# SSM stage of a streaming encoder step: dense tables, 64x64 TensorE tiles, re-laid inputs and outputs

**Profile.** One profiled execution on the slowest core, in us unless ns is written; L12 is line 12 of the kernel. 1 busy time (PEld: TensorE's weight loads), 2 busy tenths in 40 slices (PEclk: granted clock), 3 DMA queues, 4 the chain that ended last, 5 costly groups with the idle time before them and its releaser, 6 DMA issues.

```text
span 1172.1 us, 21575 instructions
## 1 busy us (share of the span) xinstructions
PE 1156.2 (99%) x8872; PEld 1066.2 (91%) x8872; DVE 735.2 (63%) x1191; ACT 563.4 (48%) x1050; POOL 291.1 (25%) x246
## 2 busy tenths in 40 slices
PE   9999999999999999999999999999999999999997
PEld 8999999999878999998889998889889889989986
DVE  5455988787686644555484453485869528635845
ACT  6555554553487833325474323354326506613632
POOL 1079999884011000000000000000034014113203
PEclk9999999999999999999999999999999999999999
DMA  9451323434300625335267212214323232241252
GB/s 218 130 145 42 92 81 108 125 115 133 99 2 11 187 86 153 104 110 189 91 214 233 74 36 91 90 37 162 106 57 109 90 90 73 90 127 50 60 179 82
DMA packets 147362, 125.04 MB, mean 107 GB/s; under 512 B 12000, under 2 KB 121504, under 8 KB 146944
## 3 DMA queue, kind: packets, MB, share of 16 engines
q1 hardware_dynamic: 132176, 109.74, 31.3%
q10 hardware_dynamic: 15088, 13.92, 3.9%
HBM read 109.02 MB, written 14.75 MB: 106 GB/s over the span
## 4 chain that ended last, share of the span: by engine, by line
PE 84%; DVE 8%; ACT 3%; POOL 2%; issue 2%; DMA 1%; DVEq 0%; ACTq 0%; POOLq 0%
PE gp L2297 30%; PE gp L2663 13%; PE sp L2663 13%; PE gp L2740 3%; DVE wL L2141 3%; PE gp L2567 3%; PE gp L2976 3%; PE sp L2976 2%; PE gp L2929 2%; PE sp L2415 1%; PE sp L2427 1%; PE sp L2895 1%; ACT sc L1168 1%; PE sp L2567 1%; DVE fL L2148 1%
## 5 line engine op out<-in xcount | busy, mean ns | idle before, releaser
L1570 DVE TENSOR_TENSOR wL<-wraw,wH 128x1024 fp32r<-128x1024 f32 x140 | 178.8, 1278 | 178.5 <-ACT wH L922 176.2
L922 ACT ACTIVATE wH<-wraw 128x1024 fp32r<-128x1024 f32 x140 | 147.5, 1054 | 243.7 <-issue 51.3
L869 POOL TENSOR_TENSOR comb<-wraw 128x512 f32<-128x512 f32 x12 | 16.2, 1348 | 650.7 <-DMA wraw<-in_w_ff 584.7
L2297 PE MATMUL gp<-aH,wH 128*128 128x288 f32 (+2 forms) x800 | 175.1, 301 | 0.0
L2297 PE MATMUL gp<-aH,wL 128*128 128x288 f32 (+2 forms) x800 | 171.4, 296 | 0.0
L2297 PE MATMUL gp<-aL,wH 128*128 128x288 f32 (+2 forms) x800 | 171.2, 296 | 0.0
L2297 PEld LDWEIGHTS gp<-aH,wH 128*128 128x128 f32 x800 | 129.3, 189 | 4.0 <-issue 1.7
L2297 PEld LDWEIGHTS gp<-aL,wH 128*128 128x128 f32 x800 | 129.8, 189 | 0.0
L2297 PEld LDWEIGHTS gp<-aH,wL 128*128 128x128 f32 x800 | 129.8, 189 | 0.0
L2663 PE MATMUL gp<-wH,fH 128*128 128x512 f32 x208 | 81.3, 391 | 0.0
L2663 PE MATMUL gp<-wL,fH 128*128 128x512 f32 x208 | 81.0, 390 | 0.0
(11 more groups left out here) (525 smaller groups left out, 2934.0 us busy)
## 6 DMA issues: line engine op xcount, KB each, us to landing
wraw<-in_w_ff SPq DMA_DIRECT2D x64, 512.0 KB, 4.3
wraw<-in_w_in SPq DMA_DIRECT2D x36, 512.0 KB, 4.0
gates_scratch<-sq ACTq DMA_DIRECT2D x16, 288.0 KB, 2.1
gate<-gates_scratch SPq DMA_DIRECT2D x16, 288.0 KB, 4.3
wraw<-in_p_att SPq DMA_DIRECT2D x8, 512.0 KB, 4.4
wraw<-in_w_glu SPq DMA_DIRECT2D x8, 512.0 KB, 4.1
wraw<-in_p_ssm SPq DMA_DIRECT2D x8, 512.0 KB, 3.9
wraw<-in_w_out SPq DMA_DIRECT2D x8, 512.0 KB, 4.0
```

Source lines behind the costliest of these rows:

```text
L869: g.tensor_tensor(block("T3"), rb[:, 4:8, :], rb[:, 0:4, :], ALU.subtract).then_inc(comb_ready, 1)
L922: s_.activation(wH[s][:], wraw[w][:], ACT.Copy).then_inc(wh_done, 1)
L1570: v.tensor_tensor(wL[s][:], wraw[w][:], wH[s][:], ALU.subtract).then_inc(wl_done, 1)
L2297: last = mm(gp[:, b + h, 0:n], w[:, k, :], y[:, k, c0:c0 + n], start=(k == 0 and w is wH[s] and y is xh), stop=(k == KT - 1 and w is wL[s]))
```

**Old kernel.**

- median of 3 runs: 1176.34 us (1175.06 to 1176.59)
- span of the profiled execution: 1172.1 us
- PE busy: 1156.2 us, 99% of the span
- PEld / DVE / ACT / POOL busy: 91% / 63% / 48% / 25%
- granted TensorE clock: 0.9 or more of full speed in all 40 slices
- chain that ended last, by engine: PE 84%, DVE 8%, ACT 3%, POOL 2%, issue 2%, DMA 1%

**Task.**

```python
z = h @ lp['w_in']
u, q, k, v, g_s, g_a = jnp.split(z, [OFF_Q, OFF_K, OFF_V, OFF_GS, OFF_GA], axis=-1)
...
bu_re = jnp.einsum('blgk,gpk->blgp', ug, bbar_re)      # inputs into states
bu_im = jnp.einsum('blgk,gpk->blgp', ug, bbar_im)
...
_, _, s_re, s_im = lax.associative_scan(scan_combine, (a_re, a_im, bu_re, bu_im), axis=1)
y = (jnp.einsum('blgp,gkp->blgk', s_re, c_re) - jnp.einsum('blgp,gkp->blgk', s_im, c_im))
...
y_ssm = jax.nn.gelu(y_ssm + lp['ssm_d'] * u32)
y_ssm = (y_ssm * jax.nn.sigmoid(y_ssm @ lp['w_glu'])).astype(x.dtype)
```

**Modification.**

- The tables of the two groups of a pair are kept without zeros (16 columns in place of 32). `table` transposes four 128x128 blocks in place of eight; ScalarE spreads the one time step needed for the local kernel into the zero-padded `xm`.
- `inputs`, `from_states` and `from_inputs` use tiles of 64x64, four positions of the array in turn. Their inputs come from `u2`, a copy with times on partitions, double-buffered and loaded by SyncE.
- Outputs come out with times on partitions too. ScalarE copies them to `ysb` and stores them, SyncE loads them back into `z` by channel. The skip D*u, added by VectorE before, is a small product on the local kernel's diagonal.
- The spread of the local kernel (eight transfers a step) is issued by SyncE, in a fixed place between weight loads. The loop of weight loads is unrolled for it.

```diff
+            def xm_copy(m):  # ScalarE
+                act.wait_ge(x_tab, 2 * m + 2)
+                for h in range(2):
+                    r = slice(64 * h, 64 * h + 64)
+                    last = s_.activation(xm[r, :, :, 16 * h:16 * h + 16]..., xd[r, :, :, :, SB - 1, :]..., ACT.Copy)
+                last.then_inc(xm_cp, 1)
...
+            def y_copy(m):  # ScalarE
+                act.wait_ge(y_ps, m + 1)
...
+                s_.activation(ysb[:], y_slot, ACT.Copy).then_inc(y_evac, 1)
+                act.wait_ge(y_evac, m + 2)
+                act.dma_start(y_away[m], ysb[:].rearrange("p w c -> p (w c)")).then_inc(y_stored, 16)
...
             def ssm_step(m):  # ScalarE
                 for i, t in enumerate(SSM_SLABS[m]):
+                    if i == 1 and m:
+                        y_copy(m - 1)
                     split_h(t + AHEAD, t + AHEAD)
                     if i == 1:
+                        xm_copy(m + 1)
                         if m < 6:
                             products(m + 2)
                         xt_copy(m + 1)
...
-                        turned_loads(m)
                         store_toep(m + 1)
...
             # SyncE
-            with sp.Fori(5, 18) as i:
-                for j in range(2):
-                    load_w(2 * i + j, j, w_of["w_in"][:, :, ds(256 * i + j * P, P)])
+            for t in range(10, 36):
+                load_w(t, t % 2, w_of["w_in"][:, :, t * P:(t + 1) * P])
...
+                if t >= 20 and (t - 17) % 3 == 0:
+                    m = (t - 17) // 3
+                    sp.wait_ge(y_ps, m)
+                    inputs_by_time(m + 1)
+                    turned_loads(m)
+                    outputs_by_channel(m - 1)
...
             def table(m):  # TensorE
...
+                pe.wait_ge(xm_cp, m + 1)
                 for c in range(2):
-                    for q in range(SB):
-                        i = SB * c + q
-                        tr(sp_[:, i // 2, (i % 2) * P:(i % 2 + 1) * P], xm[:, c, q].rearrange("p j k -> p (j k)"), ident[:])
+                    for jj in range(2):
+                        tr(sp_[:, 2 * c + jj, 0:P], xd[:, c, jj].rearrange("p b s k -> p (b s k)"), ident[:])
...
             def inputs(m):
...
                 for c in range(2):
-                    for q in range(SB):
-                        for j in range(PB):
-                            r = slice(32 * j, 32 * j + 32)
-                            last = mm(sp_[:, j, c * NB:(c + 1) * NB], xt[r, c, q, :], z[r, m, q * NB:(q + 1) * NB],
-                                      start=(q == 0), stop=(q == SB - 1), tile_position=(32 * j, 0))
+                    for jj in range(2):
+                        for b in range(2):
+                            for g in range(2):
+                                r, o = slice(64 * b, 64 * b + 64), slice(64 * g, 64 * g + 64)
+                                last = mm(sp_[o, 2 * b + jj, c * NB:(c + 1) * NB], xt[r, c, jj, o], u2[m % 2][r, 2 * jj + g, :],
+                                          start=True, stop=True, tile_position=(64 * b, 64 * g))
...
             def from_states(m, first):
-                for q in range(SB):
-                    for c in range(2):
-                        for j in range(PB):
-                            last = mm(y(q, j), zm[m % 3][:, c, j, q + 1, :], hs[:, c, j, 0:NB], start=(c == 0 and first),
-                                      stop=(c == 1 and not first), tile_position=(0, 32 * j))
+                if first:
+                    states_of(m, True, MIXED).then_inc(y_mixed, 1)
+                    return states_of(m, True, SAME)
+                states_of(m, False, SAME)
+                pe.wait_ge(y_mixed, m + 1)
+                return states_of(m, False, MIXED)
```

More of the change, by code:

```diff
@@ L158, in build @@
         pw = nxt("pw", [P, 2, 5, PAIRS])
-        xm = nxt("xm", [P, 2, SB, PB, 32])
-        zm = [nxt("zm0", [P, 2, PB, SB + 1, 32])]
+        xd = nxt("xd", [P, 2, 2, 2, SB, 16])
+        xm = nxt("xm", [P, 2, PB, 32])
+        zm = [nxt("zm0", [P, 2, PB, SB + 1, 16])]
         gmix = at(S0 + 4096, "gmix", [P, D])
         dz = at(off[0], "dz", [P, 32, PAIRS])
-        xt = nxt("xt", [P, 2, SB, P])
-        toep = [nxt("toep0", [P, P])]
+        xt = nxt("xt", [P, 2, 2, P])
+        u2 = [nxt("u2_0", [P, PB, NB])]
+        toep = [nxt("toep0", [P, CH])]
+        assert off[0] <= S0 + 23296
+        off[0] = S0 + 23296
         rho = [nxt("rho0", [P, PB, NB])]
@@ L174, in build @@
         off[0] = X0
-        zm.append(nxt("zm1", [P, 2, PB, SB + 1, 32]))
-        zm.append(nxt("zm2", [P, 2, PB, SB + 1, 32]))
-        toep.append(nxt("toep1", [P, P]))
+        zm.append(nxt("zm1", [P, 2, PB, SB + 1, 16]))
+        zm.append(nxt("zm2", [P, 2, PB, SB + 1, 16]))
+        toep.append(nxt("toep1", [P, CH]))
+        ysb = nxt("ysb", [P, PB, NB])
+        off[0] = X0 + 10752
         for n, l in (("rho", rho), ("er", er), ("ei", ei)):
@@ L189, in build @@
         ksx = at(S0 + 46624, "ksx", [P, 2, 192])
[L190 to L193, removed]
+        u2.append(at(S0 + 48928, "u2_1", [P, PB, NB]))
+        t2 = at(S0 + 51232, "t2", [P, PB, CH])
+        dmat = at(4480, "dmat", [P, 8, 16])
         vp = at(S0 + 26624, "vp", [P, 9, KV])
@@ L269, in build @@
         u_away = nc.dram_tensor("u_scratch", (8, P, TT), F32).ap()
-        t_away = nc.dram_tensor("t_scratch", (8, P, P), F32).ap()
+        t_away = nc.dram_tensor("t_scratch", (8, P, CH), F32).ap()
+        y_away = nc.dram_tensor("y_scratch", (8, P, TT), F32).ap()
         x2_away = nc.dram_tensor("x2_scratch", (P, 4, D), F32).ap()
@@ L340, in build @@
         toep_cp = sem("toep_cp")
-        away_stored = sem("away_stored")
+        u_stored = sem("u_stored")
+        t_stored = sem("t_stored")
+        y_stored = sem("y_stored")
+        u_loaded = [sem(f"u_loaded{i}") for i in range(2)]
+        y_loaded = sem("y_loaded")
+        xm_cp = sem("xm_cp")
         turned_loaded = sem("turned_loaded")
@@ L351, in build @@
         y_evac = sem("y_evac")
-        gelu_done = sem("gelu_done")
-        fin_ps = sem("fin_ps")
-        fin_cp = sem("fin_cp")
+        y_mixed = sem("y_mixed")
         va_ps = sem("va_ps")
         va_cp = sem("va_cp")
-        bias_ready = sem("bias_ready")
         dist_ready = sem("dist_ready")
@@ L384, in build @@
         kvt_cp = sem("kvt_cp")
-        smk_ps = sem("smk_ps")
-        smk_cp = sem("smk_cp")
         xs_ps = sem("xs_ps")
-        xs_read = sem("xs_read")
         xm_ready = sem("xm_ready")
@@ L602, in _, with inputs_by_time @@
                              a[f"cache_win_{win}"][0, 0, 64:128].rearrange("w h d -> w (h d)")).then_inc(stored, 16)
-            with sp.Fori(5, 18) as i:
-                for j in range(2):
-                    load_w(2 * i + j, j, w_of["w_in"][:, :, ds(256 * i + j * P, P)])
+            def inputs_by_time(m):
+                for b in range(2):
+                    for q in range(SB):
+                        r = 64 * b + 16 * q
+                        sp.dma_start(u2[m % 2][r:r + 16], u_away[m, 64 * b:64 * b + 64, q * NB:(q + 1) * NB]
+                                     .rearrange("(w k) c -> k w c", k=16)).then_inc(u_loaded[m % 2], 16)
@@ new lines, in turned_loads, with outputs_by_channel @@
+            def turned_loads(m):
+                sp.wait_ge(t_stored, 16 * (m + 1))
+                for b in range(2):
+                    for q in range(SB):
+                        r = 64 * b + 16 * q
+                        sp.dma_start(t2[r:r + 16, :, 16 * q:CH], t_away[m, 64 * b:64 * b + 64, 0:CH - 16 * q]
+                                     .rearrange("(w k) c -> k w c", k=16)).then_inc(turned_loaded, 16)
+            def outputs_by_channel(m):
+                sp.wait_ge(y_stored, 16 * (m + 1))
+                for b in range(2):
+                    for jj in range(2):
+                        for g in range(2):
+                            r = 64 * b + 32 * jj + 16 * g
+                            sp.dma_start(z[r:r + 16, m, :].rearrange("k (s c) -> k s c", s=SB),
+                                         y_away[m, 64 * jj:64 * jj + 64, (2 * b + g) * NB:(2 * b + g + 1) * NB]
+                                         .rearrange("(s k) c -> k s c", k=16)).then_inc(y_loaded, 16)
@@ new lines, in _ @@
+            for t in range(10, 36):
+                load_w(t, t % 2, w_of["w_in"][:, :, t * P:(t + 1) * P])
+                if t == 13:
+                    sp.wait_ge(coef_ready, 1)
+                    sp.wait_ge(u_stored, 16 * 8)
+                    inputs_by_time(0)
+                    inputs_by_time(1)
+                if t == 16:
+                    turned_loads(0)
+                if t >= 20 and (t - 17) % 3 == 0:
[4 more added lines that the diff above has]
+                    outputs_by_channel(m - 1)
@@ L618, in _ @@
                         load_w(t0 + j, j % 2, w_of[name][:, :, j * P:(j + 1) * P])
+                    if t0 == T_PATT and j == 2:
```

(163 more changed lines are left out.)

**Estimate beforehand.** TensorE was taken to bound the SSM stage: 3.5 us a step saved, 28 us over eight steps, less 8 coming back, mainly as waits for ScalarE, gave 1155 us, range 1147 to 1167.

**Effect.** Change in run time: -1.7%.

The kernel after takes 1156.17 us (median of 4 runs, 1155.73 to 1156.58), the kernel before 1175.89 us (4 runs, 1175.06 to 1176.59): a ratio of 0.9832, 95% interval 0.9818 to 0.9846, or 19.7 us less. Nineteen later runs of the kernel before have a median of 1175.14 us, by which it would be 19.0 us. The profiled span fell from 1172.1 to 1154.5 us, 17.6 us.

What follows compares the result with a forecast made beforehand.

Steps and rivals of the forecast that it cites:

- Four tiles at the old price: SSM products on TensorE: four 64x64 tiles overlap at about 35 ns a record, saving 1.1, 1.1 and 0.55 us a step.
- Tables, up to 0.75 us a step: TensorE's tables lose four of eight transposes and some 64-column products, saving at most 0.75 us a step.
- ScalarE's copy as a new wait, 7 us: TensorE's table waits for ScalarE's input table copy, about 1.2 us in five or six steps, 7 us.
- 28 less 8: Whole kernel: 28 us saved on TensorE over eight steps, less 8 us that come back.
- Slack elsewhere: DVE's 4.5 us of window slack exceeds a step's loss; POOL has fewer operations; weights split three slabs ahead cover SyncE's transfers.
- The rivals: Experiments' other theory: what feeds TensorE held the step; lighter GpSimd tables or transfers moved from ScalarE to SyncE paid.
- The other side: Only two 64x64 tiles overlap, products save nothing, ScalarE's wait outweighs the tables, weights late: 1182 us; chance of slower 0.07.

**Why the prediction was right, and where its sizes were off.**

**What set the time.** Before, TensorE was busy in 25.8 to 26.0 us of every window of 26 us, and a step lasted 26.46 us; after, it is busy in 23.57 us of a step of 23.4 to 24.5 us. The kernel is faster by 19.7 us because the SSM's products and transposes occupy TensorE for 3.04 us less a step. With only the order of the input products changed, so that fewer 64x64 tiles overlap, their busy time rose by 12.9 us and the kernel took 1167.65 us in place of 1156.17. That shows both that the overlap is real and that TensorE's time in this stage reaches the end nearly one for one.

**Four tiles at the old price: held.** The forecast assumed that four 64x64 tiles overlap as four 32-row tiles had. They do: 38 ns of busy time a record against 35. Inputs and outputs give 1.03 and 1.44 us a step, 2.47 together; 2.75 had been forecast.

**Tables, up to 0.75 us a step: too much.** They gave 0.57. The transposes are halved, but three short groups of products, the added one for the skip among them, stand in place of one. In all a step gave 3.04 us, not 3.5, over eight steps 24 and not 28.

**ScalarE's copy as a new wait, 7 us: right place, half the size.** TensorE waits for the copy of the input table behind the copy of y and a weight split, as forecast; but the tables come only 3.7 us late in all, 0.1 to 1.1 us a step. The 1.2 us foreseen for five or six steps does not follow from the forecast's own terms: 3.5 us until the split, 1.2 for the copy of y, 1.04 for the split and 0.6 for the small copies end 6.3 us after the evacuation of the slab began, 0.6 us behind TensorE's 5.7. The trace after has 6.1 us in two successive steps, with a wait of 0.5 us in the first; in the second the evacuation itself was late and the wait 0.97 us; five or six times 0.6 is 3.0 to 3.6 us, close to the 3.7 measured. So the path and its prices were right, and the sum was wrong. The eighth microsecond of "28 less 8" has no term at all. The gain and the loss were both too large by about 4 us, and it is luck that the errors cancelled: 28 less 8 is 20 us, 24.3 less 3.7 is 20.6, and 19.7 were measured. Moving that copy to the head of the step removed the wait and brought 1.0 us by the medians, not separable from nothing (the ratio to before is 0.9832 in both): 1.6 us came back as a wait for the next copy of ScalarE.

**Slack elsewhere: held for VectorE, not quite for SyncE.** VectorE stayed at 21.5 us of a step that is now 24, so its slack fell from 4.5 to 3 us or less. The forecast held that weights split three slabs ahead would cover SyncE's bursts. In one step 24 transfers, 0.42 us or more each, stand between two weight loads (210.8 to 224.3 us); the load landed at 228.3, ScalarE's split of that slab waited 1.4 us for it (0.8 us in the steps on either side), and the table that followed was the latest of all, 1.1 us late against 0.7 in the two steps before.

**The rivals.** Having SyncE issue the loads of the spread local kernel and of the turned inputs, as the only change to the kernel before, left 1174.95 us (ratio 0.9998, 0.9988 to 1.0008). Relieving GpSimd alone there, by leaving out a quarter of its sixteen table operations, left 1175.44 us (1.0002, 0.9993 to 1.0012). An engine that is busy in 24 of 26 us, but hardly awaited (in the steps of the kernel before TensorE waited for it once, 0.2 us), gave nothing when relieved. Not tried: the dense products with GpSimd as loaded as before. At 23 to 25 us a step it might well have held up a step of 23.4; that the lighter tables were needed to reach it is not shown.

**The other side**, two tiles overlapping instead of four, did not occur: at full flow four records start in 122 ns, and only with four products in a row on each tile did it become two. The 1182 us forecast for it held some 5 us for late weights that no row of before had priced.

**What to carry to other kernels.**

Where one engine is busy throughout a stage, count what a change takes from its queue, and then walk the queue of each engine that must deliver something new to it: here the first gave 24 us and the second took 4 back. The second had been forecast at twice what its own terms give, so such a sum is worth adding up again. Let small products on tiles of the array change the tile at every product; grouping them by tile cost 11.5 us here with the same work. A wait taken away is worth what the next wait leaves of it.

**What the runs showed of the hardware.**

**A lone tile does not stop its neighbour.** With four products in a row on one tile, records start one in 122 ns in the first and the last stretch of a group and two in 122 ns between, so the next tile's products start while the first tile's still run (the tiles are inferred from the rates). With the tiles in turn it is four in 122 ns, and with the 32-row tiles of before as well: what one tile takes for a record was the same throughout, and the number of tiles at work set the rate. Issuing by tile made the inputs' group 2.3 times as long (22.6 against 9.7 us), not four times.

**VectorE and GpSimd slow each other when they run side by side.** VectorE's groups in before between 136 and 266 us: count, busy us, mean ns.

```profile
L1753 DVE SCALAR_TENSOR_TENSOR rot<-rot,ei 128x576 f32<-128x576 f32 x5 | 6.8, 1369 | 0.0
...
L1756 DVE TENSOR_TENSOR rot<-rot,er 128x576 f32<-128x576 f32 x5 | 6.6, 1320 | 0.0
```

The same groups with GpSimd relieved:

```profile
L1753 DVE SCALAR_TENSOR_TENSOR rot<-rot,ei 128x576 f32<-128x576 f32 x5 | 3.8, 752 | 0.0
L1756 DVE TENSOR_TENSOR rot<-rot,er 128x576 f32<-128x576 f32 x5 | 3.8, 751 | 0.0
```

These instructions are the same, and take 750 ns in place of 1320 to 1370. GpSimd's 128x256 products fell from 1173 to 918 ns; its additions of 64x256, though, rose from 1072 to 1201. What counts is not how much GpSimd has to do, but whether the two meet: in the trace of before itself the second of these takes 750 ns in the last step, when GpSimd is idle, and with GpSimd's work as in after but the input products grouped by tile, the corresponding two groups took 751 ns in place of 1360 and 1339 (152 to 242 us), because they then ran while GpSimd was idle. The Trainium skill, SBUF — State Buffer, section Who interferes with whom, says that a VectorE instruction with two inputs in SBUF contends with a GpSimd instruction that reads SBUF; these have two such inputs, and the trace agrees: the second of them takes 750 ns alone and 1290 to 1370 ns beside GpSimd. VectorE's busy time in such a stage is therefore partly waiting: with GpSimd relieved it was 17 us of a window, not 22.

**The clock differs between profiles of the same work.** Between 31 and 60 us, where the change does nothing on TensorE, before's profile shows a granted clock of 1.00, after's 0.91 and 0.97, and that of before with GpSimd relieved 0.89 and 0.88 in its two windows. In the ten microseconds from 10 to 20 us TensorE had been busy 9.24, 9.01 and 9.00 us, and throughout from 20 to 31 us; what made the clock fall is not shown. A mean between the two levels of 1.2 and 2.4 GHz means part of the window at the lower one. In three profiles of kernels that give TensorE the same work up to there, the same products start within 0.2 us of each other until 43 us, but the first table at 87.7, 89.4 and 90.4 us; the later steps are 26.46 us apart in all three.
